# Forgetting attention: which queue requests the store and the fetch of each head's shifts

## The diff under test

The two requests of each head from 1 to 15 move from ScalarE's program to SP's. ScalarE keeps the copy to `fa_shift`. On SP they stand behind the spread of the inverses and in front of the parts of the weights (`fetch`); SP waits for the copy before the store, and for the landing of the store before the fetch. The first head's shifts are still requested by ScalarE in an earlier stage.

```diff
                 if h >= 2:
                     spread_inverse(sp, h - 2)
+                if h + 1 < HEADS:
+                    first_tops.keep_shift(sp, h + 1)
+                    first_tops.fetch_shift(sp, h + 1)
                 fetch(sp, h, tail)
...
                     if i == TT - EARLY + 2 and h + 1 < HEADS:
                         first_tops.shift_rows(act, h + 1)
-                        first_tops.keep_shift(act, h + 1)
-                    elif i == TT - EARLY + 4 and h + 1 < HEADS:
-                        first_tops.fetch_shift(act, h + 1)
```

## The program it belongs to

```python
def _forgetting_attention(q, k, v, log_f):
    seqlen = q.shape[2]
    scale = ATT_HEAD_DIM ** -0.5
    fcum = jnp.cumsum(log_f, axis=-1)
    outs = []
    for blk in range(seqlen // ATT_BLOCK):
        q0, q1 = blk * ATT_BLOCK, (blk + 1) * ATT_BLOCK
        s = jnp.einsum('bhqd,bhkd->bhqk', q[:, :, q0:q1], k[:, :, :q1]).astype(jnp.float32) * scale
        s = s + fcum[:, :, q0:q1, None] - fcum[:, :, None, :q1]
        qpos = q0 + jnp.arange(ATT_BLOCK)
        kpos = jnp.arange(q1)
        s = jnp.where(kpos[None, :] <= qpos[:, None], s, -jnp.inf)
        prob = jax.nn.softmax(s, axis=-1)
        outs.append(jnp.einsum('bhqk,bhkd->bhqd', prob.astype(v.dtype), v[:, :, :q1]))
    return jnp.concatenate(outs, axis=2)
```

## Where the time went without the edit

| what | value |
|---|---|
| median of 3 runs | 2825.86 us |
| lowest, highest | 2825.12, 2829.03 us |
| profiled execution, its own time | 2833.75 us |
| its span | 2831.9 us |
| granted TensorE clock, mean | 0.981 |
| forgetting attention in the span | about 821 to 1094 us |
| busy in 821 to 1094: PE, ACT, POOL, DVE | 251.29, 174.16, 193.30, 147.34 us |
| DMA share in 821 to 1094 | 0.67 |

### Profiler output for the unedited kernel

How to read it: one execution, slowest core, us unless ns; L and a number is a source line. 1 busy time by engine, 2 the same in 40 slices (tenths; PEclk the granted TensorE clock), 3 DMA queues, 4 the chain that set the end, 5 groups by cost and what they waited for, 6 DMA issues and landing times.

```text
span 2831.9 us, 36070 instructions
## 1 busy us (share of the span) xinstructions
PE 2679.8 (95%) x12952; PEld 2190.0 (77%) x12952; DVE 1979.8 (70%) x2398; ACT 1484.4 (52%) x2279; POOL 516.7 (18%) x394
## 2 busy tenths in 40 slices
PE   7999999999989999999999989999999899999996
PEld 6787878788767777887888867787788788877875
DVE  6776856565655554556446878998754898889885
ACT  5545646443336665443442557434422577777774
POOL 0000500000117774001000000000100154333432
PEclk9999999999999999999999989999999899999998
DMA  5511466743787764751221100112133799999995
GB/s 174 207 51 55 142 223 236 286 149 134 281 240 155 170 155 147 252 198 45 95 66 51 45 8 2 52 45 75 67 117 140 268 386 371 369 365 361 365 361 168
DMA packets 202061, 501.26 MB, mean 177 GB/s; under 512 B 75810, under 2 KB 76066, under 8 KB 177345
## 3 DMA queue, kind: packets, MB, share of 16 engines
q1 hardware_dynamic: 179760, 459.38, 47.9%
q0 software_dynamic: 9216, 16.81, 2.4%
q10 hardware_dynamic: 12944, 23.21, 2.3%
HBM read 444.40 MB, written 71.70 MB: 182 GB/s over the span
## 4 chain that ended last, share of the span: by engine, by line
PE 51%; DMA 14%; DVE 8%; POOL 5%; issue 5%; ACT 3%; SPq 1%; POOLq 0%; DVEq 0%; ACTq 0%; PEldq 0%
DMA ex_raw<-in_w_up_e 9%; PE ps L1446 6%; PE ps L1448 6%; PE ps L1449 6%; PE ps L917 5%; PE ps L919 5%; PE ps L918 5%; POOL fa_pl L2048 5%; DVE ex_w L3817 3%; PE ps L3667 3%; DMA ex_raw<-in_w_down_e 2%; ACT ex_w L3752 2%; PE ps L3395 1%; PE ps L2417 1%; PE ps L3397 1%
## 5 line engine op out<-in xcount | busy, mean ns | idle before, releaser
L3817 DVE TENSOR_TENSOR ex_w<-ex_raw,ex_w 128x2048 fp32r<-128x2048 f32 x190 | 430.5, 2288 | 65.1 <-ACT ex_w L3752 63.0
L3752 ACT ACTIVATE ex_w<-ex_raw 128x2048 fp32r<-128x2048 f32 x190 | 361.9, 1917 | 114.4 <-DMA ex_raw<-in_w_up_e 62.5
L3667 PE MATMUL ps<-ex_w,ex_xT 128*128 128x512 f32 x1536 | 368.0, 396 | 14.2 <-DVE ex_xT L3832 14.1
L3667 PEld LDWEIGHTS ps<-ex_w,ex_xT 128*128 128x128 f32 x1536 | 287.1, 190 | 80.2 <-issue 14.9
L794 DVE SCALAR_TENSOR_TENSOR arena<-arena,small 128x1023 f32<-128x1023 f32 (+9 forms) x168 | 213.4, 1270 | 3.6
L2048 POOL TENSOR_TENSOR fa_pl<-fa_p,fa_ph 128x512 fp32r<-128x512 f32 x192 | 196.4, 1040 | 101.4 <-ACT fa_ph L2150 99.5
L1472 ACT ACTIVATE bs_b<-arena 128x512 fp32r<-128x512 f32 x160 | 100.1, 629 | 209.4 <-PE ps L1449 183.8
L1572 DVE TENSOR_TENSOR bs_b<-arena,bs_b 128x512 fp32r<-128x512 f32 x160 | 110.3, 689 | 139.4 <-ACT bs_b L1472 139.1
L3667 PE MATMUL ps<-ex_w,ex_hT 128*128 128x512 f32 x768 | 182.8, 394 | 0.7 <-issue 0.5
L3667 PEld LDWEIGHTS ps<-ex_w,ex_hT 128*128 128x128 f32 x768 | 141.9, 188 | 30.5 <-issue 0.9
L917 PE MATMUL ps<-gb_t,gb_w 128*128 128x512 f32 x368 | 146.4, 398 | 11.5 <-DVE gb_w L1022 3.7
(11 more groups left out here) (484 smaller groups left out, 6764.7 us busy)
## 6 DMA issues: line engine op xcount, KB each, us to landing
ex_raw<-in_w_gate_e SPq DMA_DIRECT2D x64, 1024.0 KB, 13.8
ex_raw<-in_w_up_e SPq DMA_DIRECT2D x64, 1024.0 KB, 13.6
ex_raw<-in_w_down_e SPq DMA_DIRECT2D x64, 1024.0 KB, 14.1
bs_a<-h_ops SPq DMA_DIRECT2D x100, 512.0 KB, 3.7
arena<-in_w_in SPq DMA_DIRECT2D x56, 512.0 KB, 3.7
zu_a<-h_ops SPq DMA_DIRECT2D x56, 512.0 KB, 4.3
arena<-in_w_in SPq DMA_DIRECT2D x22, 1024.0 KB, 7.1
h_ops<-ko_s SPq DMA_DIRECT2D x16, 512.0 KB, 6.2
```

The source lines that it names most:

```text
L3667: mm = nc.tensor.matmul(out, l, r, start=(k == 0 and n == 0), stop=(k == kc - 1 and n == 2))
L3752: nc.scalar.activation(half_of(part[m][0], h), raw[m][:, h * W // 2: (h + 1) * W // 2], ACT.Identity).then_inc(high[m], 1)
L3817: V.tensor_tensor(half_of(part[m][1], h), raw[m][:, h * W // 2: (h + 1) * W // 2], half_of(as_f32(part[m][0]), h), ALU.subtract)\
```

## A guess before measuring

TensorE is nearly always busy and each head waits for its row of shifts, with SP's chain becoming the cycle. Six pairs of heads at 0.5 plus 4.9 us, 6 x 5.4 = 32 us more, give 2858 us, range 2838 to 2880.

## Timing with the edit

Run time went up by 1.1%.

The changed kernel takes 2860.84 us in the median of 4 runs (2859.86 to 2862.64), the kernel before 2827.05 us beside it (2825.12 to 2829.03): ratio 1.0112, 95% interval 1.0099 to 1.0124. It is 33.8 us slower.

What follows compares the result with a forecast made beforehand.

Steps and rivals of the forecast that it cites:

- The direction: Whole kernel: slower after the move, chance 0.85; within 0.2% 0.07, faster 0.08.
- the main cause: Head starts on TensorE: the row of shifts, requested late in the head on SP, lands late and TensorE stands still.
- The sum for these heads: Heads with the load of values: SP's arrival, store landing and fetch make the row 3.8 to 5.9 us late, 4.9 taken.
- the spread delays a small transfer behind it: SP's queue: the store of shifts, right behind the 256 KB spread of the inverses, takes up to 3.6 us.
- The step that failed: the odd heads: Heads without the load of values: row 0.8 to 2.9 us late, or head 1.4 us shorter; 0.5 us more taken.
- swallowed by SP's chain of requests: This stage: SP's row sums, inverses and shifts become the cycle, so ScalarE's freed wait of 16.5 us brings no gain.
- the lateness that was foretold: Starts of heads after SP's late fetch: row 0.8 to 2.9 us late in heads without the load of values.
- The strongest case against the forecast: Head starts: small transfers on SP land early enough, no head waits, ScalarE's 16.5 us return, 2809 us; chance of faster 0.08.

## Review

### Why the prediction was right, and where a step of it was wrong

The prediction was 2858 us, 32 us slower; measured were 33.8 us more. The direction, the main cause and its size were right; what happens in the heads that load no values was not. Of the 16 heads, the even ones 2 to 12 also load values; the odd ones 3 to 13 do not.

**The main cause: the row of shifts is requested too late in SP's program, in the heads that also load values.** TensorE cannot begin a head before the row of shifts has landed. ScalarE had requested it soon after it made the copy. On SP the request stands behind the row sums, the loads of the values and the store and spread of the inverses: the shifts lay ready for 8.8 us (906.48 to 915.31 us in one head) before their store was requested, and TensorE then stood still for 4.8 to 5.9 us in front of six heads, 33.2 us in all. Those heads last 21.3 us instead of 15.8: 6 x 5.5 = 33 us, about the whole of the measured loss. With the two requests still on SP, but right behind the store and the fetch of the row sums, the loss was gone (ratio 1.0000, even heads 15.6 us); so it is the place in the program that costs, not the queue. With the loads of the values left out of the changed kernel, the even heads fell to 15.9 us; so it is these loads, ahead of the shifts, that make the difference between a row in time and a row 5 us late. They hold SP up twice, by their own requests and by the store of the inverses, which lands later behind them (4.5 us instead of 1.5): from the request of the row sums' fetch to that of the spread SP took 7.9 us in the head just named (906.91 to 914.79 us) and 1.9 us in the next one (930.92 to 932.82 us), which loads no values.

**The sum for these heads held.** The prediction had the row 3.8 to 5.9 us late, 4.9 us in the middle: SP at the store 16.6 us into the head, 1.5 to 3.6 us for a store right behind the 256 KB spread, 1.5 us for the fetch. In the six heads SP requested the store 16.4 to 17.4 us after the first score, the store took 2.6 to 3.0 us and the fetch 1.4 to 1.6 us. That the spread delays a small transfer behind it holds too: with the store alone put back on ScalarE (ratio 1.0086), the fetch came first behind the spread and took 2.8 to 3.2 us, and the waits fell only to 3.8 to 4.9 us.

**The step that failed: the odd heads.** The prediction took +0.5 us for each odd head, from a row up to 2.9 us late or a head up to 1.4 us shorter, and said that the time which ScalarE no longer waits would be swallowed by SP's chain of requests. The number came out (17.67 to 18.11 us, +0.44), but by luck, as the difference of two other effects. In the odd heads the row was in time (waits of 0.2 us at most): SP reached the store 12.0 to 13.9 us into the head, where the prediction had 15.3 us. What made these heads longer was the clock. After its wait of 5 to 6 us TensorE ran at a granted clock of 0.50, 1.2 GHz, for the first 3.9 to 6.2 us of the head; the first 512-column score took 0.76 us instead of 0.39. With 20 matmuls of no use put into each of these waits, the clock stayed at 1.00 and the odd heads lasted 16.27 us: the half clock costs 18.11 - 16.27 = 1.84 us a head, 11 us in all. What made them shorter is the rest, 17.67 - 16.27 = 1.4 us a head; in the kernel before, these were the heads in which ScalarE stood waiting for the store, 2 to 2.5 us in each. So the time that ScalarE gained was not swallowed by SP: 6 x 1.4 = 8 us of it came back, and the half clock, which the prediction did not have, took it and 3 us more. The half clock also hid part of the lateness that was foretold: with the matmuls in the wait, the row came up to 1.0 us late behind the odd heads.

The Trainium skill, page "TensorE: Matmul & The Clock Gate", section "What's actually happening", says that TensorE falls to 1.2 GHz when it has been idle and that activity releases the full clock. The traces agree: 0.50 after a wait of 5.92 us, 1.00 at the same place with the wait filled.

**The balance in the trace**, from the first score of head 1 to that of head 15: 232.93 us before, 268.49 us after, +35.6 us. Of these +33.0 us are the even heads, +2.6 us the odd ones (+11.0 for the clock, -8.4 for the rest), -0.1 us heads 1 and 14.

**What ScalarE's wait was worth.** The strongest case against the forecast was that its 16.5 us come back in full. When ScalarE in the kernel before only fetched two tiles later, its wait fell to 3.1 us and the kernel to 0.9974 of its time (0.9963 to 0.9984), about 7 us. Not all came back: in four places TensorE now waited for the operands of a later head, which SP requests, 5.6 us in all, and behind the longest of these waits the clock was 0.50 for 3.3 us. With both requests early on SP the same wait stood in four places, 7.3 us in all, with a clock of 0.50 behind two of them. Both times most heads without it lasted 15.6 to 16.4 us. This shows where gain is lost; how much would come back if SP's requests were shortened was not tried.

The Trainium skill, page "DMA: Bandwidth & Descriptors", section "Issuing engines are not separate DMA queues", says that transfers run on the same DMA engines whichever engine requests them, so that another requester saves no more than the time of the requests. The traces agree as to the transfers: requested by ScalarE in the kernel before, the 4 KB store took 4.2 us beside SP's loads, the last of which landed at 959.41 us (955.10 to 959.32 us), and at most 1.4 us in the next head (972.30 to 973.69). What the requester does change, and what decided here, is when the request is reached in its program.

### What to carry to other kernels

A small transfer that the next stage waits for belongs right behind the instruction that makes its data ready, on a requester that has nothing to wait for at that time: moving it behind other requests that wait for landings adds their time to its own (here 8.8 us). To price such a move, read when the new requester reaches the new place, add the landing of what is queued just ahead and of the transfer itself, and compare with the time at which the consumer is ready; for a consumer on TensorE add the half clock after the wait, here 1.8 us on average for each wait of 4.8 to 5.9 us.

### What the runs showed of the hardware that was not expected

- After waits of 4.8 to 5.9 us TensorE's granted clock was 0.50 for 3.9 to 6.2 us; in the kernel before it was 1.00 in all of these heads (840 to 1080.9 us). 20 matmuls on data of no use in the wait kept it at 1.00.
- A 4 KB transfer requested right behind one of 256 KB in the same queue took 2.6 to 3.3 us, store or fetch, and the next one behind it, a fetch, 1.4 to 1.6 us.
